# A depthwise convolution split between two engines: three of eight tiles on TensorE instead of four

**Profile.** The page is one execution under the profiler, slowest core; times in us unless marked ns, Lnnn a source line. Parts: engine busy times, 40 slices in busy tenths (PEclk is TensorE's granted clock), DMA queues, the critical chain, the costliest instruction groups (busy, mean ns, idle before and its releaser), DMA issues.

```text
span 1352.8 us, 15184 instructions
## 1 busy us (share of the span) xinstructions
PE 1188.8 (88%) x5554; PEld 695.6 (51%) x5554; DVE 475.4 (35%) x1105; ACT 280.4 (21%) x743; POOL 161.6 (12%) x171
## 2 busy tenths in 40 slices
PE   4999989978999971999998999969699789999970
PEld 4888444644444431874686666634234544444430
DVE  3799641341221116001113777632104402222115
ACT  4015351110111112100103656521101101111102
POOL 0101500021000003000010101022130130001003
PEclk9999999879999995999998999989799599999995
DMA  9604560512999976200303545597688418999915
GB/s 313 229 1 106 173 204 0 176 77 81 357 370 367 370 258 224 94 1 31 117 15 143 184 155 175 196 404 294 258 309 294 163 63 286 372 368 369 344 54 207
DMA packets 139653, 277.42 MB, mean 205 GB/s; under 512 B 7415, under 2 KB 85432, under 8 KB 139558
## 3 DMA queue, kind: packets, MB, share of 16 engines
q1 hardware_dynamic: 117302, 198.21, 42.6%
q0 software_dynamic: 17376, 60.34, 12.0%
q10 hardware_dynamic: 4896, 17.83, 3.2%
HBM read 241.81 MB, written 35.41 MB: 205 GB/s over the span
## 4 chain that ended last, share of the span: by engine, by line
PE 75%; DMA 8%; DVE 7%; issue 4%; ACT 3%; POOL 2%; POOLq 0%; SPq 0%; ACTq 0%; DVEq 0%
PE banks L1197 18%; PE banks L1239 16%; PE banks L1257 8%; PE banks L1153 4%; PE banks L419 4%; PE banks L612 4%; PE banks L502 3%; PE banks L1229 2%; PE banks L1735 2%; PE banks L1208 2%; DMA ring<-in_cache_v 2%; PE banks L582 2%; PE banks L1099 2%; POOL owner L1679 1%; PE banks L512 1%
## 5 line engine op out<-in xcount | busy, mean ns | idle before, releaser
L1239 PE MATMUL banks<-ring,work 128*128 128x512 f32 x512 | 225.2, 593 | 5.9 <-DVE work L1468 5.9
L1197 PE MATMUL banks<-xT,ring 128*128 128x272 f32 x768 | 179.6, 394 | 0.8 <-DVE xT L1122 0.8
L1239 PEld LDWEIGHTS banks<-ring,work 128*128 128x128 f32 x512 | 97.0, 190 | 127.3 <-issue 127.3
L1197 PEld LDWEIGHTS banks<-xT,ring 128*128 128x128 f32 x768 | 145.2, 191 | 30.5 <-DVE xT L1122 1.0
L1468 DVE TENSOR_TENSOR work<-banks,par 128x512 f32<-128x512 f32 x64 | 41.2, 686 | 253.5 <-PE banks L1229 253.5
L1257 PE MATMUL banks<-ring,work 128*128 128x512 f32 x256 | 115.6, 594 | 2.0 <-ACT work L1325 2.0
L1928 DVE SCALAR_TENSOR_TENSOR xhat<-work,par,xhat 128x512 f32<-128x512 f32 x120 | 91.1, 809 | 1.6
L1257 PEld LDWEIGHTS banks<-ring,work 128*128 128x128 f32 x256 | 46.1, 190 | 48.8 <-issue 45.9
L1319 ACT ACTIVATE work<-banks 128x256 f32<-128x256 f32 x32 | 12.3, 384 | 276.3 <-PE banks L1239 276.3
L612 PE MATMUL banks<-ring,xhat 128*128 128x512 f32 x128 | 58.9, 616 | 10.2 <-DMA ring<-in_attn_w_o 10.2
L1192 PE MATMUL banks<-con 128*128 128x512 f32 x132 | 63.3, 642 | 0.0
(11 more groups left out here) (264 smaller groups left out, 1375.7 us busy)
## 6 DMA issues: line engine op xcount, KB each, us to landing
ring<-in_moe_w_gate SPq DMA_DIRECT2D x34, 1024.0 KB, 8.4
ring<-in_moe_w_up SPq DMA_DIRECT2D x34, 1024.0 KB, 10.9
ring<-in_moe_w_down SPq DMA_DIRECT2D x34, 1024.0 KB, 13.7
ring<-in_cache_v POOLq DMA_DIRECT2D x52, 512.0 KB, 7.4
work<-in_cache_k SPq DMA_DIRECT2D x44, 512.0 KB, 4.6
y_rows<-work ACTq DMA_DIRECT2D x34, 512.0 KB, 7.0
ring<-in_cache_k SPq DMA_DIRECT2D x20, 512.0 KB, 4.2
ring<-in_conv_w_pw SPq DMA_DIRECT2D x8, 1024.0 KB, 13.4
```

The source lines that it names most:

```text
L1197: mm = pe.matmul(ps[b + c][:, 0:HTOK], w, x[:, k, HTOK * c:HTOK * c + HTOK], start=(k == 0), stop=(k == KD - 1))
L1239: mm = pe.matmul(ps[2 + par_][:, :], xgT[:, k, :], gu[:, k, :], start=(k == 0), stop=(k == KD - 1))
```

**Starting point.**

| what | value |
|---|---|
| time, median of 3 runs | 1352.14 us (1346.92 to 1354.94) |
| time of the profiled execution | 1354.53 us |
| its span in the trace | 1352.8 us |
| granted TensorE clock over the span | 0.942 |
| busy: TensorE, VectorE, ScalarE, GpSimd | 1188.8, 475.4, 280.4, 161.6 us |
| VectorE taps (L1928), 120 of 128x512 | 91.1 us busy |

**Task.**

```python
def conv_module(xn, past, w_pw1, b_pw1, w_dw, b_dw, ln_g, ln_b, w_pw2, b_pw2):
    u = xn @ w_pw1 + b_pw1
    glu = u[..., :D_MODEL] * jax.nn.sigmoid(u[..., D_MODEL:])
    full = jnp.concatenate([past.astype(glu.dtype), glu], axis=1)
    conv = lax.conv_general_dilated(              # depthwise, 31 taps, causal
        full, w_dw[:, None, :], window_strides=(1,), padding='VALID',
        dimension_numbers=('NWC', 'WIO', 'NWC'), feature_group_count=D_MODEL) + b_dw
    h = jax.nn.silu(layernorm(conv, ln_g, ln_b))
    return h @ w_pw2 + b_pw2, full[:, -(CONV_WIDTH - 1):]
```

**Change tried.** Tile 4 moves from TensorE to VectorE. The five tiles' chains of taps run in the same order as before, the gate of the last tile is now computed at a fixed place between taps, and the sampled sums of tiles 4 to 7 stand between the last taps of tile 4, which have no second chain beside them. The waits that a fourth product on TensorE needed for its buffers go away.

```diff
-        PE_CONV = (4, 5, 6, 7)
-        PE_CONV_BANK = (2, 0, 1, 4)
+        PE_CONV = (5, 6, 7)
+        PE_CONV_BANK = (0, 1, 4)
...
             pe.wait_ge(sem("glu"), at("glu", 7))
-            for n in range(3):
+            for n in range(2):
                 conv_product(n)
             pe.wait_ge(sem("glu"), at("glu", KD))
-            pe.wait_ge(sem("conv_pe"), at("conv_pe", 1))
             for half in range(2):
...
-            conv_product(3)
+            conv_product(2)
...
-            for n in range(3):
+            for n in range(2):
                 conv_tile(n)
-                if n == 0:
-                    tap_weights(3)
...
-            conv_tile(3)
+            conv_tile(2)
...
                 late, turn = divmod(taken[0] - AHEAD, GLU_EVERY)
-                if turn == 0 and 1 <= late <= KD - 3:
+                if turn == 0 and 1 <= late <= KD - 2:
                     glu(late + 1)
...
                     tap(m, x + AHEAD)
                     if m + 1 < DVE_CONV:
                         tap(m + 1, x)
-                conv_sampled(m)
+                    elif x in (3, 6, 9, 12):
+                        conv_sampled(m + x // 3 - 1)
                 if m + 1 < DVE_CONV:
+                    conv_sampled(m)
                     tap(m + 1, CONVW - AHEAD)
-            glu(KD - 1)
-            for m in PE_CONV:
-                conv_sampled(m)
```

More of the change, by code:

```diff
@@ L236, in program @@
         tapw = RG(12 * 544, 3 * 4 * TAPQ * 32).rearrange("p (n b q c) -> p n b q c", n=3, b=4, q=TAPQ)
-        taps4 = WK(7856, 4 * 4 * TAPQ).rearrange("p (n b q) -> p n b q", n=4, b=4)
-        eye4 = WK(7856 + 16 * TAPQ, 32)
+        taps4 = WK(7856, 3 * 4 * TAPQ).rearrange("p (n b q) -> p n b q", n=3, b=4)
+        eye4 = WK(7856 + 12 * TAPQ, 32)
         sq = WK(0, KD * NTOK).rearrange("p (m t) -> p m t", m=8)
@@ L1560, in _ @@
                     sp.wait_ge(sem("past1"), at("past1", KD))
-                if n >= 3:
-                    sp.wait_ge(sem("pe_taps"), at("pe_taps", n - 2))
                 sp.dma_start(scratch["gates"][128 * n:128 * n + 128], gp[:, m, 0:544]).then_inc(sem("gates_out"), 16)
@@ L1835, in tap_weights @@
                     act.wait_ge(sem("pw1_mm"), at("pw1_mm", 4))
-                if n >= 3:
-                    act.wait_ge(sem("pe_taps"), at("pe_taps", n - 2))
                 for b in range(4):
@@ L2037, in laid_out @@
     taps = np.concatenate([np.asarray(inp["conv_w_dw"][0]).reshape(CONVW, D), np.zeros((1, D), np.float32)])
-    taps4 = taps.reshape(8, 4, 2, 4, 4, 32)[:, :, 1].transpose(1, 4, 2, 3, 0).reshape(128, -1)
+    taps4 = taps.reshape(8, 4, 8, 4, 32)[:, :, 5:].transpose(1, 4, 2, 3, 0).reshape(128, -1)
     t["lams"] = rows(np.concatenate([np.asarray(inp[f"attn_lambda_{n}"][0]) for n in ("q1", "k1", "q2", "k2")]))
```

**After the run.** The kernel now needs 1.4% more time.

| | before | after |
|---|---|---|
| time, median of 4 runs each | 1352.93 us (1346.92 to 1354.94) | 1372.41 us (1366.28 to 1374.38) |
| ratio, with its 95% interval | | 1.0144 (1.0098 to 1.0189) |
| profiled execution / its span | 1354.53 / 1352.8 us | 1372.30 / 1370.5 us |
| granted TensorE clock over the span | 0.942 | 0.932 |
| centring starts | 178.01 us | 195.19 us |

What follows compares the result with a forecast made beforehand. VectorE, with 31 more taps, was taken as the convolution's last engine, ending near 191.5 us; 1.5 us of means put centring at 193 instead of 178 us, so 15 us go onto the end: 1367 us, range 1357 to 1374.

Steps and rivals of the forecast that it cites:

- Which engine is last: End of the convolution: VectorE, with 31 more taps, ends near 191.5 us and TensorE waits for it.
- GpSimd against the taps: Lone taps of the fifth tile: three GpSimd products block about 6.4 us, five bias adds cost 7 us more.
- The way to the other side: GpSimd holds up no tap: VectorE ends at 175 us, time 1350.5 us; chance of within 0.5% 0.12, faster 0.04.
- The sizes in VectorE's sum: VectorE's time: next round to 159.9 us, lone taps 12.3, sampled sums 6.0, products 6.4, bias adds 7.
- a round of 31 taps and a sum: VectorE before the lone taps: one round of 31 paired taps, gates and one sampled sum takes 26.0 us.
- a product held a tap up: Lone taps: three GpSimd products still to come, about 6.4 us of blocked taps.
- the bias adds cost: GpSimd's five bias adds meet about eight taps and two sampled sums, costing up to 9 us, taken as 7.
- TensorE finishes the means in 1.5 us more: Between VectorE's end near 191.5 us and centring: TensorE needs 1.5 us, so centring starts at 193 us.
- The step that was left out: Everything behind the centring: its 15 us delay goes onto the end unchanged, with no extra for the second projection.

**Why the prediction was right, and where its sum was off.**

The forecast was slower by 15 us, at 1367 us in a range of 1357 to 1374; the kernel took 1372.41 us, 19.5 us more than before. The main cause of the loss: VectorE, with 31 more taps, became the last engine of the convolution, and the sampled sums placed between its last taps let GpSimd's operations start beside those taps, where each of them holds one up. With the sums put back behind the taps alone, the last 16 taps took 13.9 instead of 25.7 us, centring moved from 195.2 to 182.9 us, 12.3 of the 17.2 us that it had lost, and the ratio fell from 1.0144 to 1.0040. Of these 12.3 us, 9.7 lie in VectorE's end and 2.6 in the means behind it. The other 4.9 us stayed with tile 4 on VectorE even then.

- **Which engine is last.** The prediction let VectorE end at 191.5 us and TensorE wait for it. It ended at 191.12 us, and TensorE waited 22.2 us. That TensorE alone would have allowed centring at 171 us was right too: with the 16 lone taps left out it started at 170.64 us, and the ratio was 0.9951.
- **GpSimd against the taps.** The prediction read from one 14.44 us stretch of 16 taps that a GpSimd product holds up a tap, and from one scalar operation of 1.01 us that the bias adds would do so too. With the bias adds alone moved behind the layer norm, VectorE ended 8.8 us earlier (measured from the sum of tile 3, which that execution reached 0.94 us later), the ratio was 1.0065, and three taps took 2.32 instead of 6.42 us. The way to the other side, that GpSimd holds up no tap and VectorE ends at 175 us, didn't come about. Nor do the weights that stream in at that time slow the taps: with the bias adds moved they streamed on, at a DMA share of 0.97 from 170 to 180 us. The Trainium skill, page "SBUF — State Buffer", section "Who interferes with whom", says that a VectorE instruction with two inputs in SBUF contends with a GpSimd instruction that reads SBUF, and that one with a single SBUF input outside the 2-port modes and, on trn2, the reduction don't. This case agrees: taps with two SBUF inputs went from 0.75 to about 2.7 us beside the bias adds, reductions stayed at 1.18 us, and the centring, whose second input is in PSUM, kept its rate beside them. The small scalar operation behind a reduction, with one tensor in SBUF, was held up as well, from 0.24 to 0.99 us; in which mode it ran no run here shows.
- **The sizes in VectorE's sum.** Two were too large: a round of 31 taps and a sum took 25.0 us (132.17 to 157.18) and not 26.0, as it has one gate and not two, and a product held a tap up by about 1.8 us (2.56 against 0.75) and not 2.1. One was too small: the bias adds cost 8.8 and not 7 us. They met four taps and one sampled sum, not about eight taps and two sums, but held each tap up by about 2 us. The errors nearly cancelled, so the end of VectorE came out 0.4 us off. That is partly luck.
- **The step that failed: "TensorE finishes the means in 1.5 us more".** It took 4.07 us from VectorE's last tap to the centring. Two things lie in it. TensorE takes the means in the order of the tiles, so tile 4, now the last to be done, held back those of tiles 5 to 7, four means in eight pieces; with the sums behind the taps only one mean was still open, and it was 1.50 us. And after 22.2 us of waiting the granted clock was 0.50, the lower level of 1.2 GHz: the eight pieces took 3.86 us. Together that is 2.6 us more than forecast. With TensorE kept at work by needless matmuls during the wait 0.9 us of it came back, though the clock fell again before the means were done, so how the 2.6 us divide between order and clock isn't settled.
- **The step that was left out: the second projection.** The prediction passed the delay of the centring on unchanged. In the trace the projection began 17.2 us later and took 58.12 instead of 56.65 us, 1.5 us more, so that the layer behind it started 18.6 us later (257.41 to 276.05 us). In both kernels TensorE had waited 4.6 us before it, for the last stage of the layer norm. In the kernel before the granted clock was at 0.50 from 192 to 195 us and then rose; after the change it was at 0.62 from 208 to 210 us, at 0.50 from 210 to 214 us and at 0.68 in the two behind. The long wait for VectorE doesn't explain the difference: with tile 4's lone taps left out there was no such wait, and the projection took 58.13 us; with the sums behind the taps there was one, 8.7 us in four pieces, and it took 56.87 us. Why the clock rises earlier in some executions than in others stays open.
- **The balance.** 15 us were forecast at the centring and 17.2 came; 1.5 more came in the projection, 18.6 us together. The two profiled executions differ by 17.8 us in all (1354.53 to 1372.30), so about 0.9 us of this was made up again behind the projection. The medians differ by 19.5 us, but the runs of the kernel before alone spread over 8 us.

**What to carry to other kernels.**

Before an engine is given more work, look at what the others do beside it: here the same VectorE operation took 0.75 us alone and 2.7 us beside a GpSimd operation, and GpSimd was released by the very sums that were put between the taps. So put work that releases such a neighbour behind the instructions that it would hold up, or delay the neighbour until the engine on the path is past them; the bias adds weren't needed until the second projection's results came. And when the last tile moves to another engine, the order in which its results are consumed should move with it; no run here changed that order alone.

Count the slack, too, on the engine that receives the work. VectorE waited 17.9 us before the centring, but the change itself takes 7.0 of these away by making TensorE faster, and 31 taps of 0.75 us are about 23 us (an estimate from these numbers). So the best placement tried here was still 0.4% slower than before.

**What the runs showed of the hardware.**

- GpSimd's bias adds and VectorE's taps, started side by side, alternate, and both lose: the taps went from 0.75 to 2.7 us, and five bias adds from 11.63 to 13.31 us.
- Not every VectorE operation is held up beside the bias adds: a reduction kept its 1.18 us, the centring, with one input in PSUM, its rate (eight operations in 2.87 us, sixteen in 5.65 us without the adds), while the small scalar operation on 32 columns went from 0.24 to 0.99 us.
- In the run with needless matmuls, TensorE paused for 2.1 us after 20.3 us of work, started the means at a granted clock of 1.00, and had it at 0.50 from 194 to 196 us while it was working.
- The second projection, the same work behind a wait of 4.1 to 4.7 us each time, took 56.65 us before, 58.12 us after, and 58.03, 56.87, 58.13 and 56.87 us in the four experiments, whatever TensorE had done earlier.
